# Two projections under each residual update, a third in a third PSUM slot, feed-forward slots freed early, memory heads two ahead

## The edit

- Beside each update two projections are made, k step by k step together (`project_pair`), each in a slot of its own. This holds for the pre-mix, memory query and feed-forward projections.
- The banks of the attention's transposed probabilities and outputs become one tensor of two banks, which is also a third slot ("aside"), used for one projection after the pair.
- The sums of squares of the next layer's x, and the reciprocal of its norm, move from the end of a layer to the start of the next; after the last layer the sums remain and the reciprocal is gone.
- In the feed-forward a slot is freed by the first of VectorE's steps on it (the relu), and the down projections wait on a semaphore of the split (`h_split`); the first three relus are done one after the other.
- Of the memory heads, the keys of head 1 are made ahead of the update, the query of head 1 beside it, the values of head 1 after it; the sum of squares of the post-mix norm is taken in the middle of the first keys projection; the order of the weights follows.
- At the start, the second weight unit is rounded ahead of the squares of x.

```diff
@@ -130,9 +130,10 @@
 gates_last(PLAN_MLA, FEED_MLA, MLA_HEADS, NQ, 1, (3, 4))
 gates_last(PLAN_BAND, FEED_BAND, BAND_HEADS // 2, 2 * NQ, 2, (5, 9))
 PLAN_MEM = plan(MEM_HEADS, NQ, (0, 1, 2, 0))
-MEM_FIRST = 3
-PLAN_MEM[-1] = PLAN_MEM[-1][MEM_FIRST:] + [(1, 0)]
-PLAN_MEM[0].remove((1, 0))
+PLAN_MEM[-1] = [(0, 3), (1, 1)]
+for _i, _step in ((0, 0), (0, 3), (1, 1)):
+    PLAN_MEM[_i].remove((1, _step))
+MEM_FIRST = [(0, 0), (0, 1), (1, 0), (0, 2)]
 
@@ -232,8 +233,10 @@
         job_ps = [bank(f"job{i}", 2) for i in range(2)]
         scores_ps = bank("scores", 2)
         score_ps = [scores_ps[:, i * 512:(i + 1) * 512] for i in range(2)]
-        turn_ps = bank("turn", 1)
-        out_ps = bank("outp", 1)
+        aside_ps = bank("aside", 2)
+        turn_ps, out_ps = aside_ps[:, 0:512], aside_ps[:, 512:1024]
+        job_ps.append(aside_ps)
+        ASIDE = 2
@@ -293,12 +297,15 @@
                                    start=(k == 0), stop=(k == kt - 1))
                 mm.then_inc(sq_used, 1)
 
-            for k in range(KT):
-                pe.wait_ge(sq_ready, k + 1)
-                add_squares(k, KT)
             with pe.Fori(0, DEPTH) as l:
-                n = counts("job", "unit", "sq", "ready", "item")
-                at = dict(job=0, unit=0)
+                n = counts("job", "unit", "ready", "item")
+                n["sq"] = 0
+                at = dict(job=0, unit=0, h=0)
+
+                def slot_aside():
+
+                    n["job"] += 1
+                    return aside_ps
 
@@ -363,8 +370,8 @@
                             amid()
                         if each_ready and k % each_ready == 0:
                             wait_ready()
-                        if each_evicted:
-                            evicted(but=kt - k)
+                        if each_split:
+                            pe.wait_ge(h_split, l * (FF // P) + at["h"] + k + 1)
                         c = at_col + k * step
                         for w, x in ((WHI, hl[0]), (WHI, hl[1]), (WLO, hl[0])):
                             for po, nn, so in pieces:
@@ -372,6 +379,21 @@
                                                start=(k == 0 and w is WHI and x is hl[0]),
                                                stop=(k == kt - 1 and w is WLO))
                     mm.then_inc(job_done, 1)
+
+                def project_pair():
+
+                    jobs = [(unit(), slot()) for _ in range(2)]
+                    for k in range(KT):
+                        stat(k, KT)
+                        wait_ready()
+                        for s, ps in jobs:
+                            for w, x in ((WHI, U_HL[0]), (WHI, U_HL[1]), (WLO, U_HL[0])):
+                                for po, nn, so in HALVES:
+                                    mm = pe.matmul(ps[:, po:po + nn], w[:, s, k * P:(k + 1) * P], x[:, k, so:so + nn],
+                                                   start=(k == 0 and w is WHI and x is U_HL[0]),
+                                                   stop=(k == KT - 1 and w is WLO))
+                            if k == KT - 1:
+                                mm.then_inc(job_done, 1)
 
                 def plain(lhsT, rhs, m=P, pieces=HALVES):
 
@@ -520,8 +542,9 @@
                             stat(k, kt)
                     return add
 
-                project(unit(), KT, U_HL, each_ready=1)
-                for after in (None, None, latent_stats((0, QR), (1, QR)), latent_stats((2, QR)), None):
+                project_pair()
+                project(unit(), KT, U_HL, aside=True)
+                for after in (latent_stats((0, QR), (1, QR)), latent_stats((2, QR)), None):
                     project(unit(), KT, U_HL, amid=after)
 
                 def pieces_mla(h):
@@ -623,22 +646,34 @@
 
                 for e in range(KT):
                     project(unit(), KT, U_HL, each_ready=2 * (e == 0))
-                stat_m()
 
 
                 def steps_mem(h):
                     def query():
-                        project(unit(), KT, U_HL, each_ready=int(h == 0), stats=(h == 0))
-                        pe.wait_ge(kv_loaded[h % 2], (l * 4 + 2 + h // 2 + 1) * 32)
-
-                    return [lambda: project(unit(), KT, MEM_HL, pieces=[(0, MEM, 0)])] * 2 + [
-                        lambda: turn_values([(0, P, 0), (P, P, 1)]), query]
+                        if h == 0:
+                            project_pair()
+                        else:
+                            project(unit(), KT, U_HL)
+                        for b in range(2) if h == 0 else (h % 2,):
+                            pe.wait_ge(kv_loaded[b], (l * 4 + 2 + h // 2 + 1) * 32)
+
+                    def keys():
+                        project(unit(), KT, MEM_HL, pieces=[(0, MEM, 0)], amid=None if h else stat_m)
+
+                    def values_t():
+                        project(unit(), KT, MEM_HL, pieces=[(0, MEM, 0)], aside=(h == 1))
+
+                    def values():
+                        c = h % 2 * MEM
+                        turn_values([(c, P, 0), (c + P, P, 1)], but=int(h == 0))
+
+                    return [keys, values_t, values, query]
 
                 heads = [dict(q=Q[:, h % 2], k=h % 2, rows=P, tiles=MEM_TILES, vs=h % 2)
                          for h in range(MEM_HEADS)]
 
-                for step in steps_mem(0)[:MEM_FIRST]:
-                    step()
@@ -649,17 +684,20 @@
 
 
                 def chunk(first=False):
+                    if first:
+                        project_pair()
+                    for e in range(2 if first else 0, KT):
+                        project(unit(), KT, U_HL, aside=(first and e == 2))
                     for e in range(KT):
-                        project(unit(), KT, U_HL, each_ready=int(first and e == 0), stats=(first and e == 0))
-                    for e in range(KT):
-                        project(unit(), KT, H_HL, each_evicted=(e == 0))
+                        project(unit(), KT, H_HL, each_split=(e == 0))
 
                 chunk(first=True)
                 settle()
                 with pe.Fori(0, FF_CHUNKS - 2) as c:
-                    at["job"], at["unit"] = c * (2 * KT), c * (2 * KT)
+                    at["job"], at["unit"], at["h"] = c * (2 * KT), c * (2 * KT), (c + 1) * KT
                     chunk()
                 at["job"] = at["unit"] = 0
+                at["h"] = (FF_CHUNKS - 1) * KT
                 for k in ("unit", "job"):
                     n[k] += (FF_CHUNKS - 3) * 2 * KT
                 chunk()
@@ -668,9 +706,10 @@
                     plain(IDENT, ONES, pieces=[(0, P, 0)])
                 for _ in range(SPARE):
                     unit()
-                for k in range(KT):
-                    stat(k, KT)
                 counted(**n)
+            for k in range(KT):
+                pe.wait_ge(sq_ready, DEPTH * SQUARES + k + 1)
+                add_squares(k, KT)
@@ -1000,18 +1043,16 @@
                 v.scalar_tensor_tensor(out=U_HL[1][:, k], in0=X[:, k], scalar=g_col("next", k),
                                        in1=U_HL[0][:, k].bitcast(F32), op0=ALU.mult, op1=ALU.subtract)\
                     .then_inc(ready, 1)
-            dve.wait_ge(act_done, 1)
-            v.reciprocal(rstd[:, :], rstd[:, :])
-            dve.drain()
             with dve.Fori(0, DEPTH) as l:
-                n = counts("job", "gate", "ready", "ask", "done", "item", "store", "rounded")
+                n = counts("job", "gate", "ready", "ask", "item", "store", "rounded")
-                def job():
+                def job(aside=False):
 
                     n["job"] += 1
                     dve.wait_ge(job_done, l * JOBS + at["job"] + n["job"] + 1)
@@ -1038,9 +1079,9 @@
                     s = job()
                     free(v.tensor_copy(halves(dst), job_halves(s)))
 
-                def scale_job(dst):
-
-                    s = job()
+                def scale_job(dst, aside=False):
+
+                    s = job(aside)
                     free(v.tensor_tensor(halves(dst), job_halves(s), halves(rstd[:, :]), ALU.mult))
 
                 def store(ins=None):
@@ -1082,7 +1123,7 @@
                         if k == KT - 2:
                             is_ready(ins)
 
-                def update_x(name, following):
+                def update_x(name, following, between={}):
 
                     def normed(k):
                         v.scalar_tensor_tensor(out=UPD[:, k % 2], in0=M[:, k], scalar=g_col(name, k),
@@ -1092,6 +1133,8 @@
                         is_ready(lows(lambda i: X[:, i], following, U_HL, k, k + 1))
 
                     invert(rstd[:, :])
+                    for step in between.get(-1, ()):
+                        step()
                     normed(0)
                     for k in range(KT):
                         dve.drain()
@@ -1100,8 +1143,9 @@
                             normed(k + 1)
                         if k:
                             low(k - 1)
+                        for step in between.get(k, ()):
```

(97 more changed lines are left out.)

2 lines of the change are left out of this document (removed).

## The program it belongs to

```python
def trunk_layer(x, pos, l, P, mem_k, mem_v, past):
    u = rms_norm(x, P['g_pre_mix'][l])
    z = jnp.einsum('bsd,de->bse', u, P['w_in'][l])
    ...
    x = x + rms_norm(jnp.einsum('bsd,de->bse', merged, P['w_out'][l]), P['g_post_mix'][l])
    u = rms_norm(x, P['g_pre_mem'][l])
    x = x + rms_norm(memory_attend(u, mem_k, mem_v, P['w_mem_q'][l], P['w_mem_o'][l]), P['g_post_mem'][l])
    u = rms_norm(x, P['g_pre_ff'][l])
    h = jnp.square(jax.nn.relu(jnp.einsum('bsd,df->bsf', u, P['w_up'][l])))
    x = x + rms_norm(jnp.einsum('bsf,fd->bsd', h, P['w_down'][l]), P['g_post_ff'][l])
    return x, new
```

## Baseline

| what | before |
|---|---|
| time, median of 3 | 2727.99 us (2727.15 to 2732.45) |
| profiled execution: time | 2735.7 us |
| profiled execution: span | 2733.9 us |
| TensorE (PE) busy | 2539.8 us, 93% |
| VectorE (DVE) busy | 1462.7 us, 54% |
| mean granted TensorE clock | 0.968 |
| PE waiting for ScalarE's squares (L292) | 62.6 us in 16 waits |
| PE waiting for VectorE's split (L1035) | 4.7 us in 2 waits |
| reciprocals of a norm (L1070) | 24, mean 3749 ns |
| share of the chain of waits: PE, DVE | 81%, 9% |

### One profiled run, no edit

How to read it: one execution, slowest core, us unless ns; L and a number is a source line. 1 busy time by engine, 2 the same in 40 slices (tenths; PEclk the granted TensorE clock), 3 DMA queues, 4 the chain that set the end, 5 groups by cost and what they waited for, 6 DMA issues and landing times.

```text
span 2733.9 us, 46597 instructions
## 1 busy us (share of the span) xinstructions
PE 2539.8 (93%) x17836; PEld 2408.9 (88%) x17836; DVE 1462.7 (54%) x2248; ACT 798.6 (29%) x1432; POOL 829.5 (30%) x335
## 2 busy tenths in 40 slices
PE   8799999999989899999788999999999898999996
PEld 7689889889978799999687898898899787999995
DVE  5761564464564835335757516635646557254266
ACT  4442122344334311111324421223432433111112
POOL 3114223222423234334321232142134232343342
PEclk9999999999999999999889999999999999999998
DMA  4113113222212122222121121132232221222222
GB/s 143 42 33 103 47 49 95 67 88 90 79 65 90 54 78 86 85 77 85 62 78 42 58 85 47 42 101 76 76 93 78 65 91 53 80 86 85 77 86 81
DMA packets 65687, 204.73 MB, mean 75 GB/s; under 512 B 7936, under 2 KB 16000, under 8 KB 65360
## 3 DMA queue, kind: packets, MB, share of 16 engines
q10 hardware_dynamic: 47808, 174.08, 20.3%
q1 hardware_dynamic: 17680, 27.90, 3.1%
HBM read 190.93 MB, written 11.03 MB: 74 GB/s over the span
## 4 chain that ended last, share of the span: by engine, by line
PE 81%; DVE 9%; DVEq 5%; issue 2%; ACT 1%; DMA 1%; SPq 0%; ACTq 0%
PE job L371 68%; PE outp L419 4%; PE scores L399 3%; DVE rstd L1070 2%; DVEq L1097 2%; PE turn L409 1%; PE scores L292 1%; DVE arena L1061 1%; PE job L380 1%; DVEq L1133 1%; DVE rstd L1078 1%; DVEq L1243 1%; DVE x L1098 1%; DVEq L1076 1%; PE job L581 0%
## 5 line engine op out<-in xcount | busy, mean ns | idle before, releaser
L371 PE MATMUL job<-arena,w_hi 128*128 128x288 f32 (+1 forms) x9984 | 1818.4, 304 | 22.4 <-DVE q L1320 4.9
L371 PEld LDWEIGHTS job<-arena,w_hi 128*128 128x128 f32 x9984 | 1495.5, 191 | 69.4 <-issue 25.5
L682 POOL TENSOR_TENSOR w_lo<-raw,w_hi 128x1024 fp32r<-128x1024 f32 x331 | 829.3, 2505 | 1873.0 <-ACT w_hi L701 1873.0
L371 PE MATMUL job<-arena,w_lo 128*128 128x288 f32 (+1 forms) x4992 | 1086.8, 297 | 0.0
L371 PEld LDWEIGHTS job<-arena,w_lo 128*128 128x128 f32 x4992 | 816.7, 191 | 0.0
L701 ACT ACTIVATE w_hi<-raw 128x1024 fp32r<-128x1024 f32 x331 | 349.8, 1057 | 1123.3 <-PE job L371 924.9
L1044 DVE TENSOR_TENSOR tmp<-job,rstd 128x576 f32<-128x576 f32 x64 | 48.5, 757 | 233.1 <-PE job L371 232.5
L292 PE MATMUL scores<-q,const 128*128 128x288 f32 (+1 forms) x296 | 102.0, 482 | 72.3 <-ACT q L762 62.6
L419 PEld LDWEIGHTS outp<-probT,v 128*128 128x128 f32 x992 | 129.7, 191 | 42.7 <-ACT probT L794 29.1
L419 PE MATMUL outp<-probT,v 128*128 128x128 f32 x992 | 149.0, 281 | 18.4 <-DVE arena L1141 16.4
L1033 DVE CAST arena<-tmp 128x576 fp32r<-128x576 f32 x64 | 150.7, 2355 | 5.7 <-issue 1.2
(11 more groups left out here) (157 smaller groups left out, 1707.5 us busy)
## 6 DMA issues: line engine op xcount, KB each, us to landing
raw<-in_w ACTq DMA_DIRECT2D x332, 512.0 KB, 3.5
bias<-in_bias SPq DMA_DIRECT2D x16, 256.0 KB, 2.8
x<-in_x SPq DMA_DIRECT2D x4, 576.0 KB, 9.3
cs<-in_rope SPq DMA_DIRECT2D x4, 576.0 KB, 4.2
out_o_bandk<-k SPq DMA_DIRECT2D x8, 288.0 KB, 3.2
out_o_bandv<-tmp SPq DMA_DIRECT2D x8, 288.0 KB, 3.3
out_y<-x SPq DMA_DIRECT2D x1, 2304.0 KB, 6.9
bias<-in_mem SPq DMA_DIRECT2D x8, 256.0 KB, 4.9
```

Of the source, the lines that this page charges most:

```text
L371: mm = pe.matmul(ps[0:m, po:po + nn], w[:, s, c:c + m], x[:, k, so:so + nn], start=(k == 0 and w is WHI and x is hl[0]), stop=(k == kt - 1 ...
L682: nc.gpsimd.tensor_tensor(WLO[:, u % RING, :], RAWS[:, u % RAW, :], WHI[:, u % RING, :].bitcast(F32), ALU.subtract).then_inc(lo_done, 1)
```

## Timing with the edit

Change in run time: -0.42%.

The changed kernel takes 2715.92 us (2712.07 to 2720.67, 4 runs), the one before 2729.91 us on the same chip. The ratio is 0.9958, with a 95% interval of 0.9942 to 0.9974: faster by 14 us, where about 45 had been forecast. 2715.92 us lies above the range of 2668 to 2702 us. The profiled execution of the changed kernel is the slowest of its four.

A forecast was written before the change was run, and what follows sets the result against it. TensorE was taken to bound the kernel almost everywhere, except around the residual updates, where VectorE sets the pace. Gains of 12 + 18 + 9 + 9.5 - 1 = 47.5 us, less about 3 for collisions, gave 2683 us, range 2668 to 2702.

The forecast's parts named there:

- The norm's root comes some 2 us later, but a whole projection is done by then.: Beside the residual updates: eight pair steps take about 20.6 us instead of 18.5, the later root covered by a finished projection.
- Layer boundary, 12 us forecast: Between layers: pair steps from about 1348 beside the update, third projection ending near 1379 instead of 1391.6; 12 us gained.
- Memory attention, 18 us forecast in both layers: Memory attention: a query (6.43 us) and values projection (about 2.9) leave the first head's items; 9 us saved a layer.
- Feed-forward, 9 us forecast: Feed-forward: third projection runs through the root and no longer waits for VectorE's split; about 4.5 us a layer.
- End, 9.5 us forecast: Kernel end: last reciprocal and the sums and root ahead of it no longer hold the final store; about 9.5 us.
- Start, 1 us of loss forecast: Kernel start: TensorE, already busy, now also needs the second weight unit before its first sum; 1 us lost.
- The rival of pair steps at half clock throughout: Each update: pair steps take 5.1 us instead of 2.57, first weights come late; ends near 2740 us; slower given 0.03.

The follow-up runs named there:

- the run with the pre-mix part undone: Changed kernel with pre-mix sums of squares all first again, then projections one by one in two slots, reciprocal still at layer start: 2709.74 us, ratio 0.9925.

## Review

### Why the prediction was wrong

The prediction was 2683 us (range 2668 to 2702); the change brought 14 us (2729.91 to 2715.92, ratio 0.9958, 0.9942 to 0.9974). The main cause of the small gain is the order in which TensorE works beside an update. The pair was made step by step, so each sum of squares waits behind the steps of two projections. The norm's root, which needs the last sum, comes late, and most of the work behind it with it. In the stages that the change touches (start, memory attention, first feed-forward chunk, layer boundary, end) 12.3 us were gained. With the same pair made one projection after the other, and everything else as changed, these stages gained 32.3 us and the kernel took 2691.57 us (ratio 0.9877, 0.9846 to 0.9909), 24 us less.

- **"The norm's root comes some 2 us later, but a whole projection is done by then."** This is the step that failed. The rate was right (a step of 2.57 us forecast, 2.56 us measured). But it is above VectorE's 2.31 us, so the lag of the first steps, run at half clock, is never made up. From the last copy into M to the reciprocal behind the update it took 33.06 us and not 28.37 us in the feed-forward of layer 0, and 40.02 instead of 35.13 us ahead of the memory attention; with the pair in sequence it was 28.37 and 34.90 us. And the prediction priced those microseconds at nothing, as if only TensorE's work counted. By the stages, interleaving cost 5.0 us at the start, 4.3 us at the layer boundary, 6.3 and 2.5 us in the two memory stages and 0.9 and 1.1 us in the feed-forwards, 20 us in all.
- **Where the late root counts.** In the memory attention all of it does: the reciprocal comes 9.5 us later in both layers together than in sequence, and the stretch behind it is no shorter for it (186.4 against 187.1 us). At the start the reciprocal comes 5.6 us later and the stage is 5.0 us longer. In the feed-forwards a whole projection done by then is indeed worth its time: the root comes 9.7 us later in both layers together, but behind it 184.4 us follow and not 192.0.
- **What the order of the pair alone doesn't divide.** The sequence brings the sums forward, and it also ends the first projection and frees its weights earlier. With only the last sum moved ahead of the pair's last two steps, where both projections still end together, the same stages took 8.3 us less and the median was 6.7 us lower. How the other 12 us divide between the sums and the earlier first projection no run shows.
- **How TensorE's queue enters.** Sums that could have run stood behind projections: in the memory update of layer 0 the last square was done at 810.7 us and its sum began at 813.95 us. The Trainium skill, "TensorE: Matmul & The Clock Gate", section "Architectural detail: the array is 16× 32×32, not 1× 128×128", says that its queue may pull weight loads ahead of running matmuls. No run here shows a matmul overtaking another; the order in the program was the order in every trace read.
- **Layer boundary, 12 us forecast.** It gained 6.9 us (77.04 to 70.16 us), and hardly by what was forecast. With sums, projections and slots as before the change, but the sums moved inside the loop, it took 71.18 us: 5.9 us come from the loop's turn, which used to stand between the last sum and the first projection. The turn kept TensorE idle for 2.72 us, and the first projection then took 9.34 us to be emptied and not 6.80. This second part is half clock, which had set in before the turn, in the last sum. The pair and the third slot brought 1.0 us; in sequence the boundary gains 11.1 us.
- **Memory attention, 18 us forecast in both layers.** The two stages fell by 1.0 us (266.7 to 265.8 us). Putting this part back left the time at 2714.91 us, so it earned next to nothing there (1.6 us by the stages). It does save 10.0 us behind the reciprocal, but with the interleaved pair 8.4 us more are spent ahead of it. With the pair in sequence it is worth 9.6 us by the stages and 15.8 us by the medians (2691.57 us, and 2707.35 us with the part put back), so its size isn't settled closer than that. By the stages about half of the 18.6 us of projections taken out is saved. The forecast read that from the last head, which has nothing between its items; in the first head TensorE then waited 3.30 us for the first probabilities, where it had waited 0.26 us with a projection there to make.
- **Feed-forward, 9 us forecast.** 4.7 us measured (3.3 and 1.4 us). The third projection does run through the root, but VectorE then owes three splits at once, and TensorE waited for a slot soon after, 3.0 us in both layers.
- **End, 9.5 us forecast.** 6.1 us measured (38.02 to 31.95 us). The mechanism was right: the store was issued at 2726.60 us behind the last reciprocal, and now goes out right behind the update. The size was wrong: 9.5 us less than the reciprocal's end at 2726.48 us would have the update end at 2717.0 us, and VectorE ended it at 2720.4 us.
- **Start, 1 us of loss forecast.** 6.3 us lost, 6.8 us by the run with the pre-mix part undone. The forecast saw the second weight unit but not that x comes behind it on ScalarE: it waited 3.48 us for that load with the first tiles of x behind it. With the pair in sequence 5.0 us of it came back, though the first sum still starts late (12.60 us, against 9.57 before the change). So the smaller part is the load and the larger the order beside the update.
- **The rival of pair steps at half clock throughout** did not occur. In the memory update of layer 0 the clock was half for some 8 us (0.50 and 0.56 from 791.6 to 800 us, after 5.1 us of idle) and full from then on (1.00). The Trainium skill, "TensorE: Matmul & The Clock Gate", section "Part 1: The HAM clock gate", says "the default state is throttled, and activity releases the throttle"; the trace agrees (0.50 behind the idle time, 1.00 from 800 us). The rival was also added up wrongly: 20 us for each of five updates on top of 2683 us is 2783 and not 2740 us.

The stretches outside these stages sum to 2030.1 us before, 2027.4 us after, and 2017.5 and 2019.5 us in the two kernels with the pair in sequence. The later feed-forward chunks take 310.9 us in every layer of all these kernels. What differs is the attention from the start, or the boundary, to the output projection, 703.1 and 702.7 us after and 699.2 and 696.6 us in sequence. With the pair interleaved and the memory part put back it took 704.1 and 697.4 us, so differences of this size arise without the sequence too. It doesn't carry the conclusion: 20 us of the difference lie in the touched stages.

### What to carry to other kernels

Where one engine makes both a reduction on which others wait and work that only fills time, put the reduction first and the filler behind it; a step that becomes longer than that of the feeding engine delays the end of the chain by the whole accumulated lag. Before taking a projection out of a pipeline's first items, look at what waits there that it hides. Compare the stretches ahead of and behind the point on which the others wait: a part that saves 10.0 us behind it can look worthless when 8.4 us are lost ahead of it. And look at where a loop turns: here 5.9 us went with the turn once it fell into time that is idle anyway, with not one matmul less, though the half clock in them may have had another cause.

### What the runs showed of the hardware

- The granted clock of TensorE could be half after a wait of 2.43 us. Before the change the third feed-forward projection of layer 0 began after such a wait; TensorE had worked without a gap from 930.0 to 936.6 us before it. Windows of that kernel:

```profile
936.60:939.00 2.40, 0.05 (x1) 0.00 (x0) 2.25 (x4) 1.06 (x1) 0.93 (x2) 1.00 0.21 51
939.00:941.00 2.00, 1.92 (x9) 1.92 (x10) 1.93 (x3) 0.00 (x0) 2.00 (x1) 0.61 0.57 219
941.00:942.80 1.80, 1.80 (x10) 1.80 (x9) 1.65 (x3) 0.00 (x0) 0.25 (x1) 0.50 0.00 0
```

- The clock also fell without a long wait. At the layer boundary before the change TensorE made one sum of squares in each 2.31 us, with waits of 1.07 us between them, and the granted clock went from 1.00 to 0.64 within the last one (1365.6 to 1367.5 us). It was 0.50 until 1376 us.
- VectorE's cast of 128x576 took 0.46 us in some places and 2.50 us in others of one chunk. In the kernel before, 60 of the 72 casts that stand alone in the timeline took 2.14 to 2.50 us, and each of them overlapped a subtraction of weights on GpSimd (the cast at 948.94 us, GpSimd at 948.50 us for 2.62 us); of the 12 short ones none did. That these casts made TensorE wait for a slot in the changed kernel isn't shown: with the pair in sequence they are as long (2.50 and 2.49 us) and that wait is gone.
